# Decays by a running sum, multiplied into queries and keys one stage earlier, in a bidirectional RWKV-7 and mixture-of-experts layer

## What was changed

The decay steps are now formed with features on the partitions, 128 features by 512 tokens for each direction. VectorE sums them by a scan within each tile (`EDGES` = 129 edges), starting from minus the sum over the first half of the tile; ScalarE takes both exponentials; VectorE multiplies them into `kk` and `r`, and GpSimd into `bz` and `kd`, still in the mix stage. The products are stored in DRAM by SyncE's queue in the layout in which the recurrence reads them, and the recurrence loads them straight into `QR` and `BK`, with no `cumulate`, `decays` or `prep`. The norm of the keys is taken as exp(-0.5 ln s), without square root and reciprocal.

```diff
     scr = {
         name: nc.dram_tensor(f"scratch_{name}", shape, F32, kind="Internal").ap()
         for name, shape in {
-            "r": [TILES, P, DC, P], "kk": [TILES, P, DC, P], "bz": [2, TILES, P, DC, P],
-            "kd": [2, TILES, P, DC, P], "sw": [2, TILES, P, D], "v": [TILES, P, D],
+            "queries": [2, TILES, P, DC, 2 * P], "keys": [2, TILES, 2, P, DC, P], "v": [TILES, P, D],
             "blocks": [1, 2 * SQUARE], "inverses": [2, 2 * SQUARE],
         }.items()
...
+        def rows(e):
+            return slice(HEAD * e, HEAD * e + HEAD)
+
+        def from_edge(edges, z, first):
+            return edges[:, z, :, first:first + P].rearrange("p t (u s) -> p t u s", s=HEAD)
+
+        def spread_tokens(a):
+            return a.rearrange("p (t u s) -> p t u s", t=TILES, s=HEAD)
+
+        v_first = steps[:, :, :, :].rearrange("p z t s -> p (z t s)")
+
         block = ctx.enter_context(nc.Block())
 
         @block.sync
         def _(sp):
+            def spill(c):
+                sp.wait_ge(queries_done, c + 1)
+                sp.dma_start(scr["queries"][:, :, :, c, :].rearrange("z t p s -> p (z t) s"),
+                             q_out[:, :, :, :, :, :].rearrange("p z t u a s -> p (z t) (u a s)")).then_inc(chunk_out, 16)
+                sp.wait_ge(kept_keys, c + 1)
+                into = scr["keys"][:, :, :, :, c, :].rearrange("z t u p s -> p (z t u) s")
+                src = k_out[:, :, :, :, :, :].rearrange("p z t u a s -> p (z t u) (a s)")
+                sp.dma_start(into[rows(0)], src[rows(0)]).then_inc(chunk_out, 16)
+                for a in range(2):
+                    sp.dma_start(into[rows(1), :, rows(1 - a)], src[rows(1), :, rows(a)]).then_inc(chunk_out, 16)
+
...
+            load_pair(0)
+            load_pair(1)
+            spill(0)
+            load_pair(2)
+            spill(1)
+            spill(2)
+            load_pair(3)
+            spill(3)
+            spill(4)
             sp.wait_ge(proj_mm, 4 * 3)
...
-            sp.wait_ge(sw_out[0], 16)
-            sp.wait_ge(sw_out[1], 16)
-            sp.dma_start(keep["lent"][:, SW_, :], scr["sw"][0, 0]).then_inc(keep["decays_in"], 16)
+            spill(5)
+            spill(6)
             sp.wait_ge(v_mixed, DC)
             sp.dma_start(scaled_rows, w_in[2][:, :, HALF:D]).then_inc(keep["wv_load"], 16)
+            spill(7)
...
                 pool.tensor_tensor(scaled(k), shift[:, k, :], vec[:, V_MU + 2, k:k + 1].to_broadcast([P, SEQ]), ALU.mult).then_inc(v_scaled, 1)
             for c in range(DC):
-                pool.wait_ge(sw_done, c + 1)
-                pool.dma_start(scr["sw"][:, c // 2, :, columns(c % 2)].rearrange("z p d -> p z d"), tok[:, :, columns(c % 2)]).then_inc(sw_out[c % 2], 16)
-                def spill(name, z, src):
-                    dst = scr[name] if z is None else scr[name][z]
-                    pool.dma_start(dst[:, :, c, :].rearrange("t p s -> p t s"),
...
                 if c == DC - 1:
...
-                pool.wait_ge(kr_ev, 2 * c + 2)
-                spill("r", None, rT[:, :])
-                pool.wait_ge(kk_done, c + 1)
-                spill("kk", None, kk[:, :])
+                pool.wait_ge(grown, c + 1)
+                pool.tensor_copy(keep["ends"][:, 1, :, :, c], growth[:, :, :, 0])
+                pool.wait_ge(decayed, c + 1)
+                pool.tensor_copy(keep["ends"][:, 0, :, :, c], sums[:, :, :, P]).then_inc(ends_kept, 1)
                 pool.wait_ge(keys_done, c + 1)
+                if c:
+                    pool.wait_ge(chunk_out, 64 * c)
                 for z in range(2):
-                    spill("bz", z, bz[:, z, :])
-                    spill("kd", z, kd[:, z, :])
+                    grow = from_edge(growth, 0, 1) if z == 0 else from_edge(sums, 1, 0)
+                    for a, keys in enumerate((bz, kd)):
+                        last = pool.tensor_tensor(k_out[:, z, :, :, a, :], spread_tokens(keys[:, z, :]), grow, ALU.mult)
+                last.then_inc(kept_keys, 1)
 
...
             act.wait_ge(low_mm, 3)
             act.activation(keep["gate_low"][:, :], ps[0][:, :], ACT.Sigmoid).then_inc(low_ev, 1)
             for c in range(DC):
-                act.wait_ge(sw_sum, 2 * c + 2)
-                act.activation(tok[:, :, columns(c % 2)], tok[:, :, columns(c % 2)], ACT.Sigmoid).then_inc(sw_done, 1)
+                for z in range(2):
+                    act.wait_ge(sw_mm, 2 * c + z + 1)
+                    if c:
+                        act.wait_ge(summed, 2 * c)
+                    act.activation(steps[:, z, :, 1:EDGES], ps[z][:, :].rearrange("p (t s) -> p t s", s=P), ACT.Sigmoid,
+                                   bias=vec[:, V_W0 + z, c:c + 1]).then_inc(sw_done, 1)
                 act.wait_ge(proj_mm, 2 * c + 1)
                 if c:
                     act.wait_ge(keys_done, c)
                 act.activation(kT[:, :], ps[2][:, :], ACT.Copy).then_inc(kr_ev, 1)
                 act.activation(sq[:, :], ps[2][:, :], ACT.Square, scale=vec[:, V_KK, c:c + 1]).then_inc(sq_ev, 1)
+                if c:
+                    act.wait_ge(kept_keys, c)
                 for z in range(2):
                     act.wait_ge(a_mm, 2 * c + z + 1)
                     act.activation(aT[:, z, :], ps[4 + z][:, :], ACT.Sigmoid,
                                    bias=vec[:, V_A0 + z, c:c + 1]).then_inc(a_ev, 1)
+                act.preload_act_table_set("natural_log_exp_and_others")
                 act.wait_ge(norm_max, TILES + c + 1)
-                act.activation(rn[:, :], sq[:, :], ACT.Sqrt).then_inc(norm_root, 1)
+                act.activation(rn[:, :], sq[:, :], ACT.Ln).then_inc(norm_log, 1)
+                act.wait_ge(norm_log, c + 1)
+                act.activation(rn[:, :], rn[:, :], ACT.Exp, scale=-0.5).then_inc(norm_root, 1)
+                act.wait_ge(summed, 2 * c + 2)
+                if c:
+                    act.wait_ge(queries_done, c)
+                    act.wait_ge(ends_kept, c)
+                act.activation(growth[:, :, :, :], sums[:, :, :, :], ACT.Exp, scale=DECAY).then_inc(grown, 1)
+                act.wait_ge(grown, c + 1)
+                act.activation(sums[:, :, :, :], sums[:, :, :, :], ACT.Exp, scale=-DECAY).then_inc(decayed, 1)
                 act.wait_ge(proj_mm, 2 * c + 2)
-                if c:
-                    act.wait_ge(chunk_out, 16 * 6 * c)
-                    act.wait_ge(rk_done, c)
                 act.activation(rT[:, :], ps[3][:, :], ACT.Copy).then_inc(kr_ev, 1)
-            for k in range(2):
-                act.wait_ge(sw_out[k], 16 * TILES)
+            act.wait_ge(summed, 2 * DC)
             for t in range(2):
                 act.wait_ge(v_mm, t + 1)
-                act.activation(tok[:, t, 0:HALF], ps[t][:, :], ACT.Copy).then_inc(v_ev, 1)
+                act.activation(v_first[:, HALF * t:HALF * t + HALF], ps[t][:, :], ACT.Copy).then_inc(v_ev, 1)
...
                 for z in range(2):
                     if c:
-                        pe.wait_ge(sw_sum, 2 * c + z - 1)
-                    pe.matmul(ps[z][:, :], tw[way(z), P * t:P * t + P], up_w[way(z), 0, columns(h)],
-                              start=True, stop=True).then_inc(sw_mm, 1)
+                        pe.wait_ge(sw_done, 2 * c + z - 1)
+                    pe.matmul(ps[z][:, :], up_w[way(z), 0, P * c:P * c + P], tw[way(z), :], start=True, stop=True).then_inc(sw_mm, 1)
...
             for c in range(DC):
+                dve.wait_ge(sw_done, 2 * c + 2)
+                chain.link(dve.tensor_reduce(step_total[:, :], steps_flat[:, :, 1:HEAD + 1], AX_X, ALU.add))
+                chain.link(dve.tensor_scalar(steps_flat[:, :, 0], step_total[:, :], -1.0, None, ALU.mult))
+                if c:
+                    dve.wait_ge(kept_keys, c)
+                    dve.wait_ge(ends_kept, c)
                 for z in range(2):
-                    dve.wait_ge(sw_mm, 2 * c + z + 1)
-                    if c >= 2:
-                        dve.wait_ge(sw_out[c % 2], 16 * (c // 2))
-                    dve.tensor_tensor(tok[:, z, columns(c % 2)], ps[z][:, :], w0_row[:, z, columns(c % 2)], ALU.add).then_inc(sw_sum, 1)
+                    dve.tensor_tensor_scan(sums[:, z].rearrange("p t s -> p (t s)"), carry_on[:, :, :].rearrange("p t s -> p (t s)"),
+                                           steps[:, z].rearrange("p t s -> p (t s)"), 0.0, ALU.mult, ALU.add).then_inc(summed, 1)
                 dve.wait_ge(norm_mm, c + 1)
                 dve.tensor_scalar(sq[:, :], ps[6][:, :], 1e-24, None, ALU.max).then_inc(norm_max, 1)
                 dve.wait_ge(norm_root, TILES + c + 1)
-                chain.link(dve.reciprocal(rn[:, :], rn[:, :]))
-                if c:
-                    dve.wait_ge(chunk_out, 16 * 6 * c)
                 dve.scalar_tensor_tensor(out=kk[:, :], in0=kT[:, :], scalar=vec[:, V_KK, c:c + 1], in1=rn[:, :],
                                          op0=ALU.mult, op1=ALU.mult).then_inc(kk_done, 1)
```

(156 more changed lines are left out.)

105 lines of the change are left out of this document (20 added, 85 removed).

## The computation

```python
lora_w = jnp.einsum('zbsr,zrd->zbsd', jnp.tanh(jnp.einsum('bsd,zdr->zbsr', x_w, w1)), w2)
w_log = -jax.nn.softplus(-(w0[:, None, None, :] + lora_w).astype(f32)) - 0.5
decay = jnp.exp(-jnp.exp(w_log))          # = exp(-exp(-0.5) * sigmoid(w0 + lora_w))
...
kk = heads((k * k_k).astype(f32))
kk = kk / jnp.maximum(jnp.sqrt(jnp.sum(kk * kk, axis=-1, keepdims=True)), 1e-12)
k_dir = heads(k.astype(f32)[None] * (1.0 + (a - 1.0) * k_a.astype(f32)))
...
def step(state, inp):
    r_t, w_t, k_t, v_t, kk_t, a_t = inp
    sa = jnp.einsum('bhvk,bhk->bhv', state, kk_t)
    state = (state * w_t[:, :, None, :]
             - sa[..., None] * (kk_t * a_t)[:, :, None, :]
             + v_t[..., None] * k_t[:, :, None, :])
    return state, jnp.einsum('bhvk,bhk->bhv', state, r_t)
...
y = (rwkv7_scan(r_h, decay_h[0], k_dir[0], v_h, kk, a_h[0], reverse=False)
     + rwkv7_scan(r_h, decay_h[1], k_dir[1], v_h, kk, a_h[1], reverse=True))
```

## Baseline

| | |
|---|---|
| median of 3 runs | 1576.8 us (1575.57 to 1578.98) |
| profiled execution, span | 1573.7 us |
| TensorE (PE) busy | 1466.7 us, 93% |
| VectorE (DVE) busy | 516.6 us, 33% |
| ScalarE (ACT) busy | 245.0 us, 16% |
| GpSimd (POOL) busy | 177.1 us, 11% |
| chain that ended last | PE 44%, DMA 12%, DVE 2% of the span |

### Its profile

The page is one execution under the profiler, slowest core; times in us unless marked ns, Lnnn a source line. Parts: engine busy times, 40 slices in busy tenths (PEclk is TensorE's granted clock), DMA queues, the critical chain, the costliest instruction groups (busy, mean ns, idle before and its releaser), DMA issues.

```text
span 1573.7 us, 25957 instructions
## 1 busy us (share of the span) xinstructions
PE 1466.7 (93%) x11404; PEld 735.0 (47%) x11404; DVE 516.6 (33%) x725; ACT 245.0 (16%) x496; POOL 177.1 (11%) x349
## 2 busy tenths in 40 slices
PE   7999999988889899999999989989989989989996
PEld 6344445877887645434334324324324324324332
DVE  7666634766665574101101201201201201201113
ACT  3334312212222121100000000000000000000002
POOL 1323513433332220000000000000000000000000
PEclk9999999999999999999999999999999999999998
DMA  9244577776755654699999999999999999999995
GB/s 307 67 161 164 182 296 170 158 166 133 140 107 99 234 244 180 241 429 427 431 430 431 427 431 435 427 430 436 427 429 436 426 429 435 428 429 435 421 425 219
DMA packets 172502, 500.46 MB, mean 318 GB/s; under 512 B 125776, under 2 KB 134992, under 8 KB 152960
## 3 DMA queue, kind: packets, MB, share of 16 engines
q1 hardware_dynamic: 166624, 479.30, 78.6%
q0 software_dynamic: 5792, 19.89, 3.7%
HBM read 470.84 MB, written 28.33 MB: 317 GB/s over the span
## 4 chain that ended last, share of the span: by engine, by line
PE 44%; DMA 12%; DVE 2%; issue 1%; ACT 1%; DVEq 0%; SPq 0%
PE pD L1669 14%; PE pU L1639 11%; DMA ring<-in_exp_w_up 10%; PE pG L1639 9%; PE pG L1612 5%; PE pX L1600 4%; DMA ring<-in_exp_w_down 2%; DVE res L1787 1%; DVE scores_or_gates L1807 1%; PE pX L1650 1%; PE pD L1612 0%; ACT xin L1728 0%; PE pX L1688 0%; DVE res L1825 0%; ACT hidT L1745 0%
## 5 line engine op out<-in xcount | busy, mean ns | idle before, releaser
L1807 DVE TENSOR_TENSOR scores_or_gates<-scores_or_gates,pU 128x512 f32<-128x512 f32 x32 | 20.6, 684 | 737.2 <-PE pU L1639 737.2
L1639 PE MATMUL pU<-ring,xin 128*64 128x512 f32 x768 | 177.3, 617 | 26.3 <-DMA ring<-in_exp_w_up 26.3
L1639 PE MATMUL pG<-ring,xin 128*64 128x512 f32 x768 | 169.7, 594 | 6.3 <-DMA ring<-in_exp_w_gate 5.2
L1669 PE MATMUL pD<-ring,hidT 128*64 128x512 f32 x768 | 168.1, 593 | 2.3 <-ACT hidT L1745 2.1
L1639 PEld LDWEIGHTS pU<-ring,xin 128*64 128x64 f32 x768 | 55.9, 142 | 146.0 <-issue 106.8
L1612 PE MATMUL pG<-scores_or_gates 128*128 128x512 f32 x232 | 112.8, 618 | 3.4 <-DVE res L1787 1.9
L1669 PEld LDWEIGHTS pD<-ring,hidT 128*64 128x64 f32 x768 | 55.3, 137 | 108.2 <-issue 106.4
L1639 PEld LDWEIGHTS pG<-ring,xin 128*64 128x64 f32 x768 | 53.7, 137 | 110.1 <-issue 102.0
L1787 DVE TENSOR_TENSOR res<-res,pG 128x512 f32<-128x512 f32 x116 | 78.8, 687 | 43.7 <-PE pG L1612 43.6
L1612 PEld LDWEIGHTS pG<-scores_or_gates 128*128 128x128 f32 x232 | 37.0, 188 | 78.8 <-DVE res L1787 55.1
L1600 PEld LDWEIGHTS pX<-pick,y 128*128 128x128 f32 x512 | 60.9, 199 | 6.6 <-issue 4.2
(11 more groups left out here) (262 smaller groups left out, 1774.5 us busy)
## 6 DMA issues: line engine op xcount, KB each, us to landing
ring<-in_exp_w_down SPq DMA_DIRECT2D x18, 4096.0 KB, 25.8
ring<-in_exp_w_gate SPq DMA_DIRECT2D x18, 4096.0 KB, 31.5
ring<-in_exp_w_up SPq DMA_DIRECT2D x18, 4096.0 KB, 25.1
ring<-in_exp_w_gate SPq DMA_DIRECT2D x12, 2048.0 KB, 24.2
ring<-in_exp_w_up SPq DMA_DIRECT2D x12, 2048.0 KB, 18.5
ring<-in_exp_w_down SPq DMA_DIRECT2D x12, 2048.0 KB, 23.3
lent_slot<-in_exp_w_gate SPq DMA_DIRECT2D x6, 4096.0 KB, 28.7
lent_slot<-in_exp_w_down SPq DMA_DIRECT2D x6, 4096.0 KB, 30.9
```

Of the source, the lines that this page charges most:

```text
L1639: mm = pe.matmul(psum[f // 2][HEAD * s:HEAD * s + HEAD, :], xin[:, k, e, :], w[:, FF * r + HALF * f:FF * r + HALF * f + HALF], start=k == ...
L1669: mm = pe.matmul(pD[h][HEAD * s:HEAD * s + HEAD, :], hidT[:, j, c, HEAD * s:HEAD * s + HEAD], w[:, k, HALF * h:HALF * h + HALF], start=j = ...
L1807: dve.tensor_tensor(hid[:, j, :], silu[:, j, :], pU[j][:, :], ALU.mult).then_inc(hid_done, 1)
```

## On the chip

| | before | after |
|---|---|---|
| median | 1576.18 us (1573.93 to 1578.98, 4 runs) | 1560.45 us (1557.74 to 1562.0, 4 runs) |
| profiled execution, span | 1573.7 us | 1559.6 us |

The account below looks back on a forecast made before the run. TensorE was taken to pace the mix stage, and the inverse chain to bound recurrence units next after TensorE. Sum: 1576.8 - 27 (six units) - 6 (before the first) + 4 (contention, last spill) = 1548 us, range 1532 to 1566.

Parts of the forecast that it names:

- The mix chunk stays at TensorE's pace: Mix stage: TensorE sets the pace, so a chunk stays near 18.2 us; VectorE 14 to 16, GpSimd 6 to 8.
- Contention and a later last spill: Mix stage and its end: engine contention and later storing of the last products may cost about 4 us in all.
- A unit takes 30 to 31 us: Recurrence: each of six units falls from 34.9 us to 30 to 31 us.
- TensorE alone was put at 29: Recurrence: a unit of 23.2 us without preparation, plus about 6 us of kept scores; TensorE alone would allow 29 us.
- The inverse as the next bound: Recurrence: after TensorE, the chain from storing diagonal blocks to loading the inverse limits a unit to 30 to 31 us.
- The forecast of 27 us for six units: Recurrence: six units each 4.5 us shorter, 27 us gained.
- 6 us before the first unit: Before the recurrence's first unit: three cumulations, each two pieces of 1.1 us or slightly more, go, gaining 6 us.
- The reason for the gain: Recurrence: cumulating products, exponentials and six VectorE products per unit go; TensorE would allow 29 us, the inverse chain bounds next.
- the inverse's length, 26.9 us: Recurrence: from the store of a unit's diagonal blocks to the issue of its last inverse load takes 26.9 us.
- The later stages move up whole: Expert stage behind the recurrence: it streams on and moves up whole.

## Review

### Why the time came out 16 us lower, and where the prediction missed

The main cause: the recurrence became shorter by 22.3 us (267.5 to 245.3 us from TensorE's start in it to the sixth step of the state), and the pause between the mix stage and the recurrence gave 8.7 us of that back. Of the 22.3 us, 16.4 lie in five units, between the first and the sixth step of the state. There TensorE worked 9.6 us less (153.2 to 143.5 us), its cumulating products being gone (put back alone they bring 8.0 us of work back), and stood 6.7 us less (21.3 to 14.6 us). It did not stand less for the inverse (0.8 us before, 3.0 after), but for reasons that the profile doesn't name (12.3 us before, 4.4 after).

Putting parts back into the changed kernel shows what each is worth. Five units take 158.1 us with neither, 161.0 us with TensorE's cumulating products alone, 168.1 us with the six VectorE products per unit alone, and took 174.4 us in the kernel before, which has both, and exponentials and other loads besides. So VectorE's products are the larger part: 10.0 us if TensorE's are gone, and with the exponentials and those loads 13.4 us if they are there. By medians the six products alone make the kernel 9.9 us slower, TensorE's alone 4.6 us.

How VectorE's products cost time is shown for the changed kernel. They are in GpSimd's way far more than in TensorE's: GpSimd's steps of the inverse beside them take 1.29 us instead of 0.30, and TensorE's waits for the inverse grow from 4.2 to 12.5 us. With GpSimd's part cut to a fifth, the same products cost five units 0.6 us. In the kernel before GpSimd was slowed as well (1.40 us for such a step), but TensorE, with its cumulating products to do, stood only 0.8 us for the inverse. There the loss shows as standing without a named reason: with TensorE's products alone back in the changed kernel, TensorE works about as long as in the kernel before (151.5 and 153.2 us) and stands 9.5 us instead of 21.3. Why it stood there stays open.

Point by point:

- **The mix chunk stays at TensorE's pace: right.** 18.16 us against 18.17. The sizes that were estimated held as well: GpSimd multiplies for 6.6 us of a chunk (estimated 6 to 8), VectorE is busy for 16.05 us (estimated 14 to 16), which leaves 2.1 us. The logarithm is what bought this margin: with square root and reciprocal put back the chunk takes 20.07 us and the kernel 11.8 us more.
- **Contention and a later last spill (the storing of the last chunk's products), about 4 us: mis-sized.** The pause between the stages grew by 8.7 us. The prediction saw that the stores come last, but not how long they take: they are issued one behind the other from 205.4 to 215.2 us, the two half stores of the keys in 2.5 us each on average, and TensorE starts at 218.3. With the last stores spread over three queues it starts only 1.9 us earlier, so with that split most of the pause is the landing of the stores. The Trainium skill says this in "DMA: Bandwidth & Descriptors", section "Issuing engines are not separate DMA queues": several issuers share the same DMA engines, and only issue time is saved. The trace agrees: beside the other queues' stores, SyncE's 512 KB of keys take 11.1 us to land instead of 7.0, and the pause is still 9.66 us instead of 11.12.
- **The clock after the pause: not in the sum.** The granted clock falls to 0.50 while TensorE stands and is still 0.51 from 220 to 224 us, with TensorE at work since 218.3. Twenty products take 11.60 us instead of 8.75. The kernel before had a shorter such stretch (four products in 3.47 us, at the full clock 1.98), so the change's own loss is a little over 1 us, counted here in the recurrence.
- **A unit takes 30 to 31 us: nearly right, mis-sized by about 1 us.** It takes 31.6. TensorE alone was put at 29; the fastest unit measured took 30.1, and with the inverse cut short the mean is still 31.2. The inverse as the next bound shows in one of the five units: TensorE stands 2.98 us for it and runs at half the clock behind that. Another 4.4 us of the five units are standing without a named reason, which the prediction did not have. The forecast of 27 us for six units was in fact 16.4 us in five, with the sixth in the stretch from TensorE's start to the first step of the state.
- **6 us before the first unit, for three cumulations, besides 4.5 us of that first unit: too much.** From TensorE's start to the first step of the state the time fell by 5.9 us in all, slow clock included. What the cumulations ahead of the first unit gave by themselves was not run apart.
- **The reason for the gain: half right.** The prediction reckoned with TensorE's work first and with the inverse as the next bound. That TensorE and not the inverse set the units of the kernel before agrees with its trace (0.8 us of waiting for the inverse). TensorE's cumulating products alone, put back, cost 4.6 us by medians (8.5 by ratios), and 2.9 us of five units. That VectorE's products lengthen the inverse was not in it: the prediction took the inverse's length, 26.9 us, as given (from that inverse's own store, at 335.44 us, it is 28.3), whereas the change shortens GpSimd's part from 13.6 to 14.5 us down to 11.7 or 11.8. Without that, the inverse would have held five units at 168.1 us instead of 158.1. The Trainium skill has the rule in "SBUF — State Buffer", section "Who interferes with whom": a VectorE instruction with two SBUF inputs contends with a GpSimd instruction that reads SBUF. The traces agree (1.29 and 1.40 us for steps of 0.30 us).
- **The later stages move up whole: right**, 1096.6 and 1096.0 us from the sixth step to the end.

The sum forecast was -33 + 4 = -29 us. Measured, it is -22.3 + 8.7 - 0.6 = -14.1 us in the profiled executions and -15.7 by the medians. Two terms were too kind, the recurrence by 11 us and the boundary by 5; the time lies inside the stated range, near its upper end.

Still open: 10.0 and 2.9 us do not add up to 16.4. The remaining 3.5 us may lie in ScalarE's exponentials and copies, in the loads, or in an interplay of TensorE's and VectorE's products, which were never put back together; nor was any of the others put back by itself. And the 7.9 us by which TensorE's standing without a named reason fell, nearly half of the 16.4 us, were seen in one trace of each kernel and not tested.

### What to carry to other kernels

Work on a mostly idle VectorE can cost time if the kernel waits for a chain that runs through GpSimd: look for GpSimd instructions that take four times their usual length, and at what VectorE multiplies just then. Whether such work is worth removing is tested by shortening the chain it disturbs, with and without it. A wait that putting work back brings into the changed kernel need not have been there in the kernel before: read the same wait in both traces. When stores are moved to the end of a stage, count the time of the last ones up to their landing as a pause of the next stage, and see first whether another queue helps.

### What the runs showed of the hardware

- VectorE and GpSimd slow each other at products of two SBUF operands, in both directions: VectorE 0.69 to 1.67 us for 128x512 (0.69 if it starts first), GpSimd 0.30 to 1.29 us for 128x63. A VectorE operation with one input in PSUM, at the same place, left GpSimd at 0.31 us.
- Half the key stores, 256 KB each, kept SyncE's queue for 2.5 us apiece on average at the boundary, the 512 KB store ahead of them for 0.59 us.
- Behind a pause of TensorE of 2.98 us inside a unit (it works again from 401.0 us) the granted clock is 0.50 from 402 to 404 us: a wait on the critical path costs more than its own length.
- In the five units of the kernel before, TensorE has 14 pauses without a named reason, 12.3 us together. 12 of them end 2.2 to 2.8 us after the start of a 16 KB transfer on the instruction queue. Whether it waits there for its instructions was not tested.
